# A hybrid decoder layer on eight cores: heavy units spread over the weight stream, values in one PSUM bank, the gate product from x and the unscaled output, and nine landing slots with three high buffers

## The chip, the cores and the metric

The kernel runs on the 8 cores of one Trainium2 chip, as one program; the cores exchange nothing. The metric is the device time of the slowest core in microseconds, median of several executions; the profile is of one execution, on its slowest core. Engines are called TensorE (PE in rows, PEld its weight loads), VectorE (DVE), ScalarE (ACT), GpSimd (POOL) and SyncE (SP, which issues all DMAs).

## The reference

One decoder layer on 256 tokens with 2048 features, all in float32:

```python
h = rms_norm(x, pre_norm_g)
q_a, k_a, v_a, z_a, f_a, q_b, k_b, v_b, z_b, g_a, g_b = split(h @ w_in)
log_f = log_sigmoid(f_a + b_forget)
y_a = forgetting_attention(q_a, k_a, v_a, log_f)      # 8 heads of 128, causal, decayed
y_a = (y_a * silu(z_a)) @ w_o_fox
y_b = sliding_window_sink_attention(rope(q_b), rope(k_b), v_b, sinks)  # 16 heads of 64, 2 kv
y_b = (y_b * silu(z_b)) @ w_o_swa
merged = sigmoid(g_a) * y_a + sigmoid(g_b) * y_b
x = x + rms_norm(merged @ w_out, post_norm_g)
x = x + sigmoid(x @ w_ple_gate) * (p @ w_ple)
```

## The kernel before

**Cores.** Core c holds 64 tokens of its own (`OWN`) and one half of the output columns. It computes keys and values for all 256 tokens, everything else for its own 64, and of the last two products only its half of the columns.

**Precision.** Each float32 matmul operand is split in two fp32r parts, high and low. Where the own tokens are the stationary operand (`both`, L880 and L881), high and low tokens stand side by side as 128 columns, and two matmuls per 128 features suffice: weights high and weights low, 512 columns each. Keys, values and forget-gate rows use `three` (L885 to L887): high x high, high x low, low x high.

**The weight stream.** All weights come as 123 units of 1 MB (128 partitions x 2048), loaded in one order by SyncE (L395) into a ring of `RING` = 8 slots of `w_st`. A load into a slot waits until TensorE has finished the unit that lay there (`unit_done`). ScalarE writes the high part of a unit (`w_high`, L477) into one of `PARTS` = 4 buffers `w_hi`, once the unit that used the buffer is done; VectorE then subtracts it to get the low part (`w_low`, L624) into `w_lo`, which has one buffer per slot. Both run `LEAD` = 3 units ahead of TensorE. The first and last unit are split in four columns (L474, L620). From the last output product on (`FIRST_LATE`) three units' high parts go to memory that has come free, and their splits are placed by hand among the norm's operations.

**Order.** `CHUNKS` is the order of the products; a chunk is 4 units (`UNITS_OF` lists the others). A light unit is 8 matmuls of 512 columns. Heavy units are the keys `ka` (8), `kb` and `vb` (48 matmuls of 256 columns each), and the values `va`: two chunks of four units with 24 matmuls of 512 columns, in two PSUM banks, each unit alternating with a light one. The keys come one after each four light units, units 4 to 49; the values are units 60 to 66 and 74 to 80. Then follow yb, ya, 16 output units (98 to 113), `ple` (114) and 8 gate units (115 to 122).

**Tasks.** What lies between units (evacuations from PSUM, folds that add the two halves of a product and turn it to feature-major with 8 small matmuls, L943, scores, exponentials, values, norms) is placed by `_place(u, task, n)` into `AFTER[u]`. Each engine walks the same list in order: TensorE after unit u, ScalarE with the high split of unit u+3 ahead of the tasks of u, VectorE with the low split of u+3 behind them. An engine's queue is in order, so a task that waits holds up all behind it.

**The start.** The own tokens, unit 0, a small input, unit 1, the residual tokens `xr` and then the rest are loaded. ScalarE and VectorE split the residual tokens in two halves of 8 tiles (`rest_split`, L594 and L850) with the splits of unit 2 between. GpSimd adds the own squares pairwise (L443), and computes the rotary angles (L410 to L429). The residual squares (L544) are summed by TensorE in 64 one-column matmuls (L949) behind unit 4.

**The end.** The output is evacuated, folded, squared and multiplied by the norm's gain (`out_g`); the squares' sums (L949 on `sc`), mean (L653), power -0.5 on GpSimd (L459), a diagonal and a matmul (L955) give the norm's row; then `x_new = out_g * row + x` in four steps (L819, L821), its high and low parts (L583, L825) and the gate units, which wait for them (`xn_ready`).

Of the kernel before, what the change touches and what calls it, by code (L numbers as in the profile page):

```python
# [7 lines left out]
F32 = mybir.dt.float32  # L8
# [9 lines left out]
P = 128  # L18
# [18 lines left out]
N = 512  # L37
# [14 lines left out]
CHUNKS = [("qb", 0), ("kb", 0), ("qb", 1), ("vb", 0), ("zb", 0), ("ka", 0), ("zb", 1), ("ka", 1), ("ga", 0), ("ka", 2),  # L52
# [3 lines left out]
CHUNKS += [("out", _n) for _n in range(D_MODEL // N)]  # L56
CHUNKS += [("ple", 0)]
CHUNKS += [("gate", _n) for _n in range(D_HALF // N)]
LAST_OUT, LAST_GATE = ("out", D_MODEL // N - 1), ("gate", D_HALF // N - 1)
UNITS_OF = {"kb": 1, "vb": 1, "ka": 1, "ple": 1, "yb": 2, "ya": 2}  # L60
BANKS_OF = {"va": 2, "ple": 2}

UNITS, FIRST, LAST, BANK = [], {}, {}, {}
_bank = 0
for _c in CHUNKS:
    _c = _c if isinstance(_c, list) else [_c]
    for _j in range(UNITS_OF.get(_c[0][0], 4)):
        for _what, _n in _c:
            if _j == 0:
                FIRST[_what, _n] = len(UNITS)  # L70
                BANK[_what, _n] = _bank
                _bank += BANKS_OF.get(_what, 1)
            LAST[_what, _n] = len(UNITS)
            UNITS.append((_what, _n, _j))
# [5 lines left out]
RING = 8  # L80
PARTS = 4
LEAD = 3
LATE = 3

FIRST_LATE = LAST[LAST_OUT] + PARTS + 1


AFTER = {}


def _place(u, task, n):
    AFTER.setdefault(u, []).append((task, n))


for (_what, _n), _u in sorted(LAST.items(), key=lambda item: item[1]):
    if (_what, _n) == LAST_OUT:


        _tiles = KT // CT
        _place(_u, "evacuate", (_what, _n))  # L100
        _place(_u, "split", _u + 2)
        for _task in ("fold", "out_gain", "out_sums", "out_mean"):
            _place(_u, _task, (_what, _n))
        _place(_u, "split", _u + 3)
        _place(_u, "split_high", _u + 4)
        _u += 1
        _place(_u, "evacuate", ("ple", 0))
        _place(_u, "out_scale", 0)
        for _i in range(GATES):
            _place(_u, "fold", ("e", _i))  # L110
        for _i in range(_tiles + 1):
            if _i < _tiles:
                _place(_u, "new_sum", _i)
                _place(_u, "new_high", _i)
            if _i:
                _place(_u, "new_low", _i - 1)
            if _i == 1:
                _place(_u, "split_high", _u + 4)
        for _i in range(2):
            _place(_u, "split_low", _u + 3 + _i)  # L120
        for _i in range(5, U_END - _u):
            _place(_u, "split", _u + _i)
# [3 lines left out]
    elif _what in FOLDED:  # L126
        _place(_u, "evacuate", (_what, _n))
        _place(_u + (1 if _what == "ya" else 2), "fold", (_what, _n))
        if _what in ("zb", "za"):
            _place(_u + 3, "silu", (_what, _n))  # L130
        if _what == "out":
            _place(_u + 3, "out_gain", (_what, _n))
            _place(_u + 4, "out_sums", (_what, _n))
        if _what == "gate":
            _place(_u + 3, "result", (_what, _n))
        if _what == "ya":
            for _i, _task in enumerate(("merge", "merged_high", "merged_low")):
                _place(_u + 2 + (_i + 1) // 2, _task, _n)
    elif _what != "ple":
        _place(_u, "evacuate", (_what, _n))  # L140
_place(1, "rest_square", 0)
_place(4, "rest_sums", 0)
_place(4, "masks", 0)
_place(5, "small_split", 0)
_place(7, "trig", 0)
_place(8, "rest_spread", 0)
for _n in range(FOX_HEADS):
    _place(LAST["ka", _n] + 1, "ka_scale", _n)
# [1036 lines left out]
```

## Time and profile before

| | us |
|---|---|
| median of 3 runs | 441.44 |
| the three runs | 441.44, 439.23, 455.36 |
| the profiled execution | 438.29 |
| its span on the slowest core (core 1) | 436.5 |
| spans of the 8 cores | 429.3 to 436.5 |
| mean granted clock of the 8 cores | 0.940 to 0.963 |
| DMA | 132.11 MB, mean 303 GB/s |

A row of a stretch gives, for a window in us from the span's start, the busy time of each engine with the count of instructions in brackets, the granted clock of TensorE as a share of 2.4 GHz, the busy share of the 16 DMA engines, and GB/s. A row of the timeline is start, duration, engine, line, operation, output and inputs, and in square brackets the idle time before it with what ended it. Matmuls are pipelined: their pace is read from start to start, not from their durations. A row of a wait is its total, its count and its longest.

### The profile page before, as it was taken

How to read it: one execution, taken by the hardware profiler on the slowest of the kernel's cores; microseconds unless marked ns; L12 is line 12 of the kernel's file. 1: busy time of each engine (PE TensorE's matmuls, PEld its weight loads, DVE VectorE, ACT ScalarE, POOL GpSimd, SP SyncE). 2: the span in 40 equal slices, each digit the busy share in tenths (PEclk: the TensorE clock that was granted, in tenths of full speed). 3: DMA queues.
4: the chain of work that ended last, by engine and by line, in shares of the span. 5: the costliest groups of instructions: out<-in, count | busy, mean ns of one | idle time of the engine just before them, and what ended most of it. 6: DMA issues, size and time to landing. Idle time of an engine off the chain costs nothing.

```text
span 436.5 us, 5429 instructions; the slowest of 8 cores (429.3 to 436.5 us)
## 1 busy us (share of the span) xinstructions
PE 389.3 (89%) x2104; PEld 320.6 (73%) x2104; DVE 332.9 (76%) x309; ACT 294.9 (68%) x288; POOL 36.0 (8%) x33
## 2 busy tenths in 40 slices
PE   0649999899999999999989999999998796988696
PEld 0428988688888789889867788877886675866574
DVE  2889184889878988887977649865698887877694
ACT  4587165877867866886766559643987676767571
POOL 4299100020000000000000010000000000000200
PEclk9867699999999999999999999999999986999689
DMA  7999766989999999999999999997699999999930
GB/s 201 340 341 335 264 192 209 327 273 303 334 330 332 330 315 321 336 342 336 333 349 336 342 311 327 340 335 276 230 312 333 347 337 320 348 345 340 332 126 24
DMA packets 19033, 132.11 MB, mean 303 GB/s; under 512 B 2112, under 2 KB 2624, under 8 KB 3392
## 3 DMA queue, kind: packets, MB, share of 16 engines
q1 hardware_dynamic: 19008, 131.76, 90.6%
q8 instruction: 17, 0.28, 0.4%
q14 instruction: 8, 0.07, 0.1%
HBM read 131.49 MB, written 0.26 MB: 302 GB/s over the span
## 4 chain that ended last, share of the span: by engine, by line
PE 59%; issue 27%; DMA 7%; DVE 4%; ACT 1%; SPq 1%; POOLq 1%; POOL 0%; DVEq 0%; ACTq 0%
PE acc L880 14%; PE acc L881 13%; PE acc L885 7%; DMA w_st<-w_stream 7%; PE acc L886 7%; PE acc L887 7%; PE tp L943 4%; PE tp L949 2%; DVE w_lo L624 2%; PE sc L965 1%; DVE stationary L850 1%; ACT w_hi L477 1%; PE tp L1038 1%; PE yv L992 1%; PE sc L975 1%
## 5 line engine op out<-in xcount | busy, mean ns | idle before, releaser
L624 DVE TENSOR_TENSOR w_lo<-w_st,w_hi 128x2048 fp32r<-128x2048 f32 x118 | 270.8, 2311 | 46.4 <-ACT w_hi L477 45.9
L477 ACT ACTIVATE w_hi<-w_st 128x2048 fp32r<-128x2048 f32 x118 | 223.3, 1913 | 51.5 <-DMA w_st<-w_stream 33.6
L880 PE MATMUL acc<-w_hi,stationary 128*128 128x512 f32 x340 | 147.4, 434 | 31.5 <-DVE w_lo L624 14.1
L881 PE MATMUL acc<-w_lo,stationary 128*128 128x512 f32 x352 | 146.7, 417 | 0.0
L880 PEld LDWEIGHTS acc<-w_hi,stationary 128*128 128x128 f32 x340 | 68.9, 203 | 52.9 <-issue 20.7
L881 PEld LDWEIGHTS acc<-w_lo,stationary 128*128 128x128 f32 x352 | 71.2, 202 | 14.9
L885 PE MATMUL acc<-stationary,w_hi 128*128 128x256 f32 x160 | 45.6, 285 | 0.0
L886 PE MATMUL acc<-stationary,w_hi 128*128 128x256 f32 x160 | 45.1, 282 | 0.0
L887 PE MATMUL acc<-stationary,w_lo 128*128 128x256 f32 x160 | 45.0, 281 | 0.0
L943 PEld LDWEIGHTS tp<-fold,chunk 128*128 128x128 f32 x256 | 34.6, 201 | 9.7 <-issue 7.5
L943 PE MATMUL tp<-fold,chunk 128*128 128x64 f32 x256 | 34.2, 280 | 5.2 <-issue 5.2
L885 PEld LDWEIGHTS acc<-stationary,w_hi 128*128 128x128 f32 x160 | 30.6, 191 | 1.2 <-issue 0.8
L886 PEld LDWEIGHTS acc<-stationary,w_hi 128*128 128x128 f32 x160 | 30.5, 191 | 0.2
L887 PEld LDWEIGHTS acc<-stationary,w_lo 128*128 128x128 f32 x160 | 30.5, 191 | 0.0
L885 PE MATMUL acc<-w_hi,stationary 128*128 128x512 f32 x64 | 25.8, 403 | 1.4 <-DVE w_lo L624 1.4
L880 PE MATMUL acc<-w_hi,yT 128*128 128x512 f32 x64 | 26.6, 416 | 0.0
L881 PE MATMUL acc<-w_lo,yT 128*128 128x512 f32 x64 | 26.0, 406 | 0.0
L886 PE MATMUL acc<-w_lo,stationary 128*128 128x512 f32 x64 | 25.3, 395 | 0.0
L887 PE MATMUL acc<-w_hi,stationary 128*128 128x512 f32 x64 | 25.3, 395 | 0.0
L455 POOL COPY log_f_rows<-log_f 128x256 f32<-128x256 f32 x4 | 4.3, 1085 | 231.7 <-PE sc L978 197.1
L495 ACT ACTIVATE kaT<-acc 128x256 f32<-128x256 f32 x8 | 3.1, 384 | 20.8 <-PE acc L887 20.8
L885 PEld LDWEIGHTS acc<-w_hi,stationary 128*128 128x128 f32 x64 | 12.0, 188 | 5.3 <-DVE w_lo L624 1.9
(160 smaller groups left out, 324.8 us busy)
## 6 DMA issues: line engine op xcount, KB each, us to landing
w_st<-w_stream SPq DMA_DIRECT2D x121, 1024.0 KB, 11.4
w_st<-w_stream SPq DMA_DIRECT2D x4, 512.0 KB, 11.8
xr<-x_rest SPq DMA_DIRECT2D x1, 1536.0 KB, 15.3
own_sb<-x_own SPq DMA_DIRECT2D x1, 538.5 KB, 4.7
small_sb<-small SPq DMA_DIRECT2D x1, 256.0 KB, 9.7
out_y<-gated SPq DMA_DIRECT2D x2, 128.0 KB, 1.7
values_mem<-w_f SPq DMA_DIRECT2D x1, 64.0 KB, 18.7
p_sb<-p_own SPq DMA_DIRECT2D x1, 64.0 KB, 20.0
```

The source lines that it names most:

```text
L477: act.activation(high(u), w_st[:, u % RING, :], ACT.Copy).then_inc(hi_ready, 1)
L624: dve.tensor_tensor(w_lo[:, u % RING, :], w_st[:, u % RING, :], high(u).bitcast(F32), ALU.subtract).then_inc(lo_ready, 1)
L850: dve.scalar_tensor_tensor(out=h_low[:, k, OWN:SEQ], in0=xr[:, k, :], scalar=gain_sb[:, 0, k:k + 1], in1=h_high[:, k, OWN:SEQ].bitcast(F32 ...
L880: pe.matmul(out_, lhs, high(u, cols), start=start, stop=False)
L881: return pe.matmul(out_, lhs, w_lo[:, u % RING, cols], start=False, stop=stop)
L885: pe.matmul(out_, lhs[0], rhs[0], start=start, stop=False)
L886: pe.matmul(out_, lhs[0], rhs[1], start=False, stop=False)
L887: return pe.matmul(out_, lhs[1], rhs[0], start=False, stop=stop)
L943: r_ = pe.matmul(out_[:, i * OWN:(i + 1) * OWN], src[:, i * P:(i + 1) * P], fold[:, :], start=True, stop=True)
L949: r_ = pe.matmul(out_, src[:, k, :], ones[:, 0:1], start=(k == 0), stop=(k == KT - 1))
L965: r_ = pe.matmul(sc[a * OWN:(a + 1) * OWN, 0:SEQ], qbT[rows, p, :], kbT[rows, p // (SWA_PAIRS // SWA_KV), :], start=True, stop=True)
L975: pe.matmul(sc[:, 0:SEQ], log_f_rows[:, t, :, :].rearrange("p a s -> p (a s)"), neg_tri[:, t, :], start=(t == 0), stop=False)
```

## The change

1. **Order.** `CHUNKS` becomes `LIGHT`, the order of the light products, and `HEAVY`, which puts 18 heavy units at fixed positions, 1 to 77, mostly four to six light units apart. The key unit `kb` moves to position 1. `ple` moves ahead of the outputs (unit 98); outputs are 99 to 114, gates 115 to 122.
2. **Values.** Four chunks of 256 value columns, two units each; a unit holds 8 feature tiles. Both token halves lie in one bank, and a unit has 48 matmuls of 256 columns.
3. **Gate.** The gate's stationary operand is x and out_g side by side (64 + 64 columns), high and low apart (`gT`), with `three` instead of `both`: 12 matmuls of 512 per unit instead of 8. The norm's row is applied at the evacuation, as scale 1 on the x rows and the norm's factor on the other 64; the fold adds them. The gate units no longer wait for x_new.
4. **Buffers.** `RING` 9, `PARTS` 3, `LEAD` 2; no late high parts in other memory.
5. **Lists.** `AHEAD` is the list that ScalarE and VectorE walk; tasks of ya and out may stand one step earlier in it than in TensorE's `AFTER`.
6. **Start.** The residual tokens are loaded ahead of unit 1; all of them are split after the splits of unit 1 and ahead of those of unit 2. GpSimd adds the residual squares pairwise too, and TensorE needs two one-column matmuls (behind unit 7). The angles are computed on one 256-column half, the cosine's derived from it.

```diff
-RING = 8
-PARTS = 4
-LEAD = 3
-LATE = 3
+RING = 9
+PARTS = 3
+LEAD = 2
+LIGHT = [("qb", 0), ("qb", 1), ("qa", 0), ("zb", 0), ("ga", 0), ("zb", 1), ("qa", 1), ("gb", 0), ("za", 0), ("ga", 1), ("gb", 1),
+         ("yb", 0), ("za", 1), ("ga", 2), ("yb", 1), ("gb", 2), ("ga", 3), ("yb", 2), ("gb", 3), ("yb", 3), ("ya", 0), ("ya", 1),
+         ("ya", 2), ("ya", 3), ("ple", 0), ("out", 0), ("out", 1), ("out", 2), ("out", 3), ("gate", 0), ("gate", 1)]
+HEAVY = {1: ("kb", 0, 0), 5: ("ka", 0, 0), 9: ("vb", 0, 0), 13: ("ka", 1, 0), 18: ("va", 0, 0), 19: ("va", 0, 1),
+         25: ("ka", 2, 0), 30: ("ka", 3, 0), 37: ("va", 1, 0), 38: ("va", 1, 1), 44: ("ka", 4, 0), 50: ("ka", 5, 0),
+         56: ("va", 2, 0), 57: ("va", 2, 1), 63: ("ka", 6, 0), 69: ("ka", 7, 0), 76: ("va", 3, 0), 77: ("va", 3, 1)}
...
+    if _what == "out":
+        _last = _n == D_MODEL // N - 1
+        _place(_u, "evacuate", (_what, _n), 1)
+        _place(_u + 1, "fold", (_what, _n), 1)
+        _place(_u + 1, "out_gain", (_what, _n), 1)
+        _place(_u + 1, "out_high", _n, 1)
+        _place(_u + 1, "out_low", _n, 1)
+        _place(_u + 2, "out_sums", (_what, _n), 1)
+        if _last:
+            _place(_u + 2, "out_mean", 0)
+            _place(_u + 4, "out_scale", 0)
+            for _i in range(D_MODEL // N):
+                _place(_u + 4 + (_i + 1) // 2, "new_sum", _i)
...
-_place(4, "rest_sums", 0)
+_place(3, "small_split", 0)
 _place(4, "masks", 0)
-_place(5, "small_split", 0)
-_place(7, "trig", 0)
+_place(6, "trig", 0)
+_place(7, "rest_sums", 0)
 _place(8, "rest_spread", 0)
+_place(LAST["gb", D_MODEL // N - 1] + 2, "x_split", 0)
...
+            sp.dma_start(xr[:, :, :], x_rest).then_inc(rest_loaded, 16)
             for u in range(1, U_END):
...
             def w_high(u):
-                if PARTS <= u < FIRST_LATE:
+                if u >= PARTS:
                     act.wait_ge(unit_done, u - PARTS + 1)
-                elif u >= FIRST_LATE + LATE:
-                    act.wait_ge(unit_done, u - LATE - PARTS + 1)
...
+                elif what == "gate":
+                    pe.wait_ge(x_ready, 1)
+                    pe.wait_ge(og_ready, j + 1)
+                    for i in range(UK):
+                        if u == U_END - 1:
+                            pe.wait_ge(lo_ready, splits(u) + i + 1)
+                        k = UK * j + i
+                        r_ = three(bank(what, n)[:, :], [gT[:, k, a, :, :] for a in range(2)], parts(u, slice(i * N, (i + 1) * N)),
+                                   k == 0, k == KT - 1)
...
+                    for i in range(VK):
+                        k = VK * j + i
                         for t in range(NT):
-                            r_ = three(bank(what, n, t)[:, :], [h_[:, k, t * P:(t + 1) * P] for h_ in (h_high, h_low)],
-                                       parts(u, slice(i * N, (i + 1) * N)), k == 0, k == KT - 1)
+                            r_ = three(bank(what, n)[:, t * VN:(t + 1) * VN], [h_[:, k, t * P:(t + 1) * P] for h_ in (h_high, h_low)],
+                                       parts(u, slice(i * VN, (i + 1) * VN)), k == 0 and t == 0, k == KT - 1 and t == NT - 1)
...
-            w_high(2)
             rest_split(1)
             for u in range(U_END):
-                if u + LEAD < LAST[LAST_OUT] + 2:
+                if u + LEAD < U_END:
                     w_high(u + LEAD)
-                for what, n in AFTER.get(u, ()):
+                for what, n in AHEAD.get(u, ()):
                     task(what, n)
```

## Rows read from the trace of the kernel before

**Rows 1.** Stretches of core 1: busy us by engine, then clock, DMA share, GB/s.

```profile
23.00:60.00 37.00, 30.19 (x158) 26.57 (x159) 24.17 (x24) 21.94 (x23) 21.09 (x12) 0.68 0.85 284
60.00:100.00 40.00, 38.06 (x239) 32.43 (x238) 31.54 (x35) 30.31 (x32) 2.39 (x1) 1.00 0.85 270
100.00:207.00 107.00, 107.00 (x720) 91.72 (x719) 90.66 (x91) 80.14 (x89) 0.00 (x0) 1.00 0.99 328
...
231.00:306.00 75.00, 75.00 (x355) 59.67 (x354) 52.18 (x43) 44.12 (x38) 1.95 (x3) 1.00 0.96 322
306.00:320.00 14.00, 14.00 (x81) 12.05 (x80) 10.47 (x10) 13.91 (x15) 0.00 (x0) 1.00 0.79 257
320.00:404.00 84.00, 71.55 (x341) 56.10 (x340) 69.35 (x47) 60.12 (x48) 0.00 (x0) 0.94 1.00 336
404.00:418.00 14.00, 9.83 (x34) 7.97 (x32) 9.94 (x18) 9.82 (x12) 2.52 (x1) 0.63 0.98 344
418.00:436.50 18.50, 14.21 (x69) 11.44 (x67) 12.46 (x12) 6.42 (x10) 0.00 (x0) 0.96 0.06 20
```

**Rows 2.** Waits of the DMA queue: total us, times, longest.

```profile
SPq L395 <- PE acc L881: 241.9, 96, 12.0
SPq L395 <- PE acc L887: 105.7, 18, 7.0
```

**Rows 3.** The page: engines over the whole span, and the costliest groups.

```profile
PE 389.3 (89%) x2104; PEld 320.6 (73%) x2104; DVE 332.9 (76%) x309; ACT 294.9 (68%) x288; POOL 36.0 (8%) x33
...
L624 DVE TENSOR_TENSOR w_lo<-w_st,w_hi 128x2048 fp32r<-128x2048 f32 x118 | 270.8, 2311 | 46.4 <-ACT w_hi L477 45.9
L477 ACT ACTIVATE w_hi<-w_st 128x2048 fp32r<-128x2048 f32 x118 | 223.3, 1913 | 51.5 <-DMA w_st<-w_stream 33.6
L880 PE MATMUL acc<-w_hi,stationary 128*128 128x512 f32 x340 | 147.4, 434 | 31.5 <-DVE w_lo L624 14.1
```

**Rows 4.** TensorE timeline: neighbouring matmuls of 512 columns, of 256, and at lower clock.

```profile
190.69 0.40 PE L881 MATMUL acc<-w_lo,stationary 128*128 128x512 f32 x1
190.92 0.40 PE L880 MATMUL acc<-w_hi,stationary 128*128 128x512 f32 x1
...
195.35 0.28 PE L887 MATMUL acc<-stationary,w_lo 128*128 128x256 f32 x1
195.47 0.28 PE L885 MATMUL acc<-stationary,w_hi 128*128 128x256 f32 x1
...
368.10 0.63 PE L881 MATMUL acc<-w_lo,stationary 128*128 128x512 f32 x1
368.53 0.63 PE L880 MATMUL acc<-w_hi,stationary 128*128 128x512 f32 x1
```

**Rows 5.** ScalarE timeline: evacuation of the last values, and of the last gate chunk.

```profile
306.09 1.27 ACT L502 ACTIVATE values_mem<-acc,r_col 128x512 f32<-128x512 f32 x2 [5.32 <-PE acc L887]
...
431.17 0.60 ACT L488 ACTIVATE chunk<-acc 128x512 f32<-128x512 f32 x1 [3.39 <-PE acc L881]
```

**Rows 6.** Timeline behind the key unit that ends at 156.1, and one load wait.

```profile
156.10 0.39 ACT L495 ACTIVATE kaT<-acc 128x256 f32<-128x256 f32 x1 [3.03 <-PE acc L887]
...
158.00 1.00 PE L943 MATMUL tp<-fold,chunk 128*128 128x64 f32 x8
...
159.27 4.49 DVE L624 TENSOR_TENSOR w_lo<-w_st,w_hi 128x2048 fp32r<-128x2048 f32 x2 [1.05 <-ACT w_hi L477]
...
220.21 1.91 ACT L477 ACTIVATE w_hi<-w_st 128x2048 fp32r<-128x2048 f32 x1 [1.66 <-DMA w_st<-w_stream]
```

**Rows 7.** Timeline of the first 55 us: single rows of VectorE, GpSimd and TensorE.

```profile
6.67 3.88 POOL L443 TENSOR_TENSOR chunk<-chunk 128x512 f32<-128x512 f32 x4 [5.02 <-ACT chunk L597]
...
26.87 4.46 DVE L850 SCALAR_TENSOR_TENSOR stationary<-xr,own_sb,stationary 128x192 fp32r<-128x192 f32 x8
...
43.76 8.76 PE L949 MATMUL tp<-ones,gates 128*64 128x1 f32 x64
...
52.55 0.33 DVE L653 TENSOR_SCALAR r_col<-tp 64x1 f32<-64x1 f32 x2 [9.80 <-PE tp L949]
```

More of the change, by code:

```diff
@@ L447, in _ @@
             angles()
+            pool.wait_ge(rest_square, 1)
+            add_pairs(rest_sq, 4)
             t_read(pool, ("rest_sums", 0))
@@ L533, in task @@
             def task(what, n):
[L534 to L536 removed]
+                if what == "evacuate":
                     evacuate(*n)
@@ L734, in task @@
             def task(what, n):
-                if what in ("split", "split_low"):
-                    w_low(n)
-                elif what == "rest_sums":
+                if what == "rest_sums":
                     dve.wait_ge(t_done, T_INDEX[what, n] + 1)
@@ L901, in unit @@
                     take_bank(what, n, BANKS_OF.get(what, 1))
-                if what in FOLDED:
+                if what in FOLDED and what != "gate":
                     if what in PROJECTED:
@@ L1015, in task @@
                     t_free(pe, (what, n))
-                    pe.wait_ge(rest_square, 1)
-                    sums(t_bank((what, n))[OWN:P, 0:1], rest_sq[:, :, 0:P - OWN])
-                    sums(t_bank((what, n))[:, 1:2], rest_sq[:, :, P - OWN:REST]).then_inc(t_done, 1)
+                    pe.wait_ge(pair_sums, 8)
+                    pe.matmul(t_bank((what, n))[OWN:P, 0:1], rest_sq[:, 0, 0:P - OWN], ones[:, 0:1], start=True, stop=True)
+                    pe.matmul(t_bank((what, n))[:, 1:2], rest_sq[:, 0, P - OWN:REST], ones[:, 0:1], start=True,
+                              stop=True).then_inc(t_done, 1)
                 elif what == "rest_spread":
@@ L1064, in task @@
                     pe.wait_ge(out_square, n[1] + 1)
-                    sums(sc[0:OWN, 0:1], out_sq, range(n[1] * CT, (n[1] + 1) * CT)).then_inc(sums_done, 1)
+                    sums(sc[OWN:P, 0:1], out_sq, range(n[1] * CT, (n[1] + 1) * CT)).then_inc(sums_done, 1)
                 elif what == "out_scale":
                     pe.wait_ge(diagonal_ready, 2)
-                    spread(yv[:, 0:OWN], diagonal[0:OWN, :]).then_inc(out_spread, 1)
+                    pe.matmul(yv[:, 0:OWN], ones[OWN:P, :], diagonal[OWN:P, :], start=True, stop=True).then_inc(out_spread, 1)
                 elif what == "scores":
@@ L1106, in stream @@
             units.append(cut(features(columns_[:, n * N:(n + 1) * N])[rows], UK))
-        elif what in PROJECTED + ("va",):
+        elif what == "va":
+            c = COLUMN[what] + n * VN
+            units.append(cut(features(w_in[:, c:c + VN])[j * VK * P:(j + 1) * VK * P], VK))
+        elif what in PROJECTED:
             c = COLUMN[what] + n * N
```

208 lines of the change are left out of this document (91 added, 117 removed), and 3 rows, old and new, of the table CHUNKS.

## Prediction

> **What bounds the kernel now.** I read the stretches first [rows 1]. From 100 to 306 us TensorE has no idle time in the busy sums (107.00 of 107, 75.00 of 75), while the DMA engines are at 0.96 to 0.99: two resources run side by side there. From 320 to 404 DMA is at 1.00 and TensorE at 71.55 of 84, so loads set the pace. From 23 to 100 neither is full: DMA 0.85, TensorE's granted clock 0.68 in the first part. From 306 to 320 DMA falls to 0.79, and from 418 to the end it is at 0.06, which is work after the last landing. Then the waits of the DMA queue [rows 2]: its issue line L395 waited 241.9 + 105.7 us for TensorE's unit ends, so a load starts when a slot comes free. Then the groups by line [rows 3]: a low split costs VectorE 2.29 us, a high split ScalarE 1.91, 118 times each. Last, TensorE's real pace, from one start to the next [rows 4]: 0.23 us for 512 columns, 0.11 to 0.12 for 256, and 0.43 for 512 at the lower level of the clock (1.2 instead of 2.4 GHz). A light unit (8 matmuls of 512) is thus 1.87 us, a heavy one (48 of 256, or 24 of 512) 5.6. A load of 1.0486 MB at the 336 to 344 GB/s of the full stretches takes 3.08 us.
>
> So the end can be written as P + D + E: P is when the last heavy unit ends (unit 80, at 306.1, [rows 5]) and lets load 88 go; D is from there to the last landing (418.0, from the DMA share in [rows 1]), 111.9 for 35 loads; E is 18.5. The sum is 436.5, the span.
>
> **D and E.** With nine slots the last heavy unit, now 77, releases load 86: 37 loads instead of 35, so D = 111.9 + 2 x 3.08 = 118.1. That TensorE keeps up is needed: a gate unit grows from 8 matmuls to 12, 2.8 us at the full clock, which the 3.08 of a load still covers; 45 units with their folds, splits and merges are some 119 us of VectorE's queue against D + the last unit's 7, so the cover is only about 6 us. E shrinks: today TensorE stands from 404 to 413 behind the norm's sums, the power on GpSimd and x_new, and then has eight gate units left. After, a gate unit needs only x and the unscaled output, so it follows its load. Unit 121 lands 3.1 before the last, is split in 0.2 + 1.91 + 2.29, and needs 2.8: it ends 4.1 after the last landing; unit 122 needs 2.8 more, and evacuation to store is 5.3 as now (431.17 to 436.5, [rows 5]). E = 4.1 + 2.8 + 0.2 + 5.3 = 12.5 (11 to 19: no gain if the gates queue up). The 16 stationary splits of x and output are a few VectorE operations of about 0.42, in slots that waited for loads: nothing.
>
> **P, work.** Up to unit 77 the new order holds the same 18 heavy units, but three light ones and one fold (0.9 with its gap, [rows 6]) fewer than up to unit 80 now: 3 x 1.87 + 0.9 = 6.5 less. The values' eight heavy units are now 48 matmuls of 256 columns instead of 24 of 512; by [rows 4] 2 x 0.117 = 0.234, so nothing is lost (ends: 0, and 1 us for all eight). The weight loads double, but at 0.19 us they overlap as they do for the keys today.
>
> **P, start.** The 64 one-column matmuls of rest_sums cost 8.8 us [rows 7], VectorE stood 9.80 behind them [rows 7], and the next unit ran at 0.43 per matmul, 1.5 more. They become two matmuls behind adds on GpSimd. Against that, unit 1 is now a key unit, which needs all residual tokens split: ScalarE takes w1 first (lands about 19, since the tokens are sent ahead of it), then the sixteen parts; VectorE's two halves take 3.1 and 4.5 (the second by [rows 7]), so the key unit starts near 32 instead of 37, but it ends near 40 with two units behind it. rest_square stands on ScalarE behind the evacuation of that key unit, and the third-next high split behind rest_square: 0.4 + 2.8 + 1.9 + 2.3 = 7.4 against 3.8 of matmuls, a stall of 3.6. Further waits: 1.1 behind small_split, 1.9 for rest_spread, 2.0 for rotate_q. Followed step by step, unit 13 ends at about 91.0 with 4 heavy and 10 light done; today unit 14 ends at 91.8 with 3 and 12, that is 1.9 less work. The gain is 0.8 + 1.9 = 2.7 (ends: 10 gained, 4 lost).
> The pair adds of the residual squares are 2880 columns on GpSimd; the 960 of the own squares took 3.88 [rows 7], so about 11.6 us, done by 55, before they are wanted at 60. The second half of VectorE's split of the tokens took 4.46 for 8 instructions with GpSimd at work. I charge VectorE nothing for the adds, because it has idle time there; if its splits there stretch in the same measure, by 1.4 times, five of them lose 4 us, inside the ends above.
> The Trainium skill (SBUF — State Buffer, Who interferes with whom) says that a VectorE instruction with two SBUF inputs contends with a GpSimd instruction that reads SBUF. By that rule the pair adds would block VectorE's subtractions outright, and the start would give back its whole gain; the 4.46 agrees in direction.
>
> **P, a DMA wait that goes.** Around 207 to 223 TensorE had used up the loads (the high split waited 1.66 for one, [rows 6]); two such gaps cost TensorE 0.9 and 1.7, 2.6 in all. Spread heavy units keep it behind the loads there: 2.6 less.
>
> **P, three high buffers.** This is the term against. A high split of unit u+3 may start only when unit u is done, and then needs ScalarE's evacuation 0.39 and split 1.91 ([rows 6] shows the first after a key unit), and VectorE's 2.2 (back to back). TensorE has only u+1 and u+2 to cover it: 3.7 us if both are light, where today three units (5.6) cover it. After a heavy unit VectorE has been idle and must then deliver all but one of the light units that follow and the next heavy. For a gap of five: 2.4 + 4 x 2.22 + 2.6 of other VectorE work = 13.9 (the 2.6 is an estimate: VectorE's 332.9 [rows 3] less 283 for 123 splits leaves 50, about half of it between units 13 and 77, over ten gaps). There are ten gaps of 4 to 6 light units between 13 and 77, five on average, and 14 heavy units: 10 x 13.9 + 14 x 5.6 = 217.4. TensorE alone needs 14 x 5.6 + 50 x 1.87 + 64 x 0.5 = 204 (0.5 for folds and scores per unit: 107 us of [rows 1] hold 7 heavy and 27 light units, 89.7, the rest over 34). The difference is 13 us. Ends: 0, if other queue slack hides it, and 28, if ScalarE's exponentials, copies and evacuations lengthen the loop of every triple of light units by 1 us more. I take 13: the trace shows VectorE at 90.66 of 107 with the cover of three, so with heavy units idle it cannot catch up for nothing.
>
> **Sum.** P = 306.1 - 6.5 - 2.7 - 2.6 + 13 = 307.3. P + D + E = 307.3 + 118.1 + 12.5 = 437.9 against 436.5. Around the span the profiled execution has 1.8 (438.29), so 439.7; the median of the runs is 441.44, 0.72% above that execution, which makes 442.9, say 443. A measurement of this kernel tells about 2% from no change: 432.6 to 450.3.
>
> **Rivals.**
> A. The gaps cost nothing: VectorE gets ahead because score work is thinner than I spread it. Then P is 294, and the time 13 less, 430. For it: from 231 to 306 VectorE has only 52.18 of 75 [rows 1]. Against: that was with four buffers and values alternating with light units.
> B. Slower: the loop over three high buffers binds in every light stretch, not only after heavy units. Place: units 13 to 77; price 28 instead of 13, so 458; from 20 us on it is slower by over 2%. For it: after the key unit that ended at 156.1 the low split of its successor by four was ready at 161.5, and 5.4 us [rows 6] is more than two light units with their tasks (4.7). Against: spread over three units it adds only fractions.
> C. The clock. TensorE waits for loads in the outputs, and the stretch 404 to 418 of [rows 1] had a granted clock of 0.63 after its idle time, with 0.43 per matmul [rows 4]. A gate unit of 12 is then 5.1 us, over the load's 3.08; if all eight ran so, 8 x 2.0 = 16 and a time of 459; one or two of them, 3 us. The 5 us of unbroken work before today's gates return to the full clock speak for the small case.
> The Trainium skill (TensorE: Matmul & The Clock Gate, HAM oscillation — how this bites in real kernels) describes bursts of matmuls between waits for DMA that start at the low clock each time. By that rule C would be the whole 16 us; 360 to 370 in today's outputs agrees for a few matmuls only.
>
> **How the numbers follow.** Forecast 0.50, A with a better start 0.25, B 0.17, C 0.08. The likeliest gives 443. For 8 in 10 I reach down to A, 430, and up to the near part of B and C, 455. Faster by over 2%: 0.25; within: 0.50; slower: 0.25.
>
> **What would show it.** Right: DMA share near 0.85 to 0.95 until about 307 and 1.00 after; TensorE's wait for the low split at L880 grows from 14.1 us [rows 3] by 10 or more, with ScalarE's high split waiting for TensorE; rest_sums a single short pair; last landing near 425; 12 to 13 us after it; no stop before the gates. Wrong: VectorE's idle time behind heavy units without a wait of TensorE after them (A); waits of TensorE in each light unit (B); 0.43 per matmul in the gates (C); values' matmuls slower than 0.12; TensorE stopped again ahead of the gates for out_high and out_low.

## The result and the profile after

The changed kernel takes 505.22 us (median of 4 runs, 503.88 to 506.04); the kernel before took 448.40 beside it (4 runs, 439.23 to 472.16). The ratio is 1.147, 95% interval 1.140 to 1.154, taken against the 441.44 and 439.23 among the four of the kernel before: slower, and far outside 430 to 455. The profiled execution has a span of 503.0 on its slowest core (core 7; all eight: 497.1 to 503.0). In some executions of any of these kernels the cores of one die show a lower granted clock than the others and take longer (455.36 and 472.16 of the kernel before are such): they are left out of the ratios, and such dies of the distances below.

The stretches of the kernel after, cut at the ends of units 77, 97 and 114; columns as in [rows 1]:

```profile
13.00:100.00 87.00, 58.68 (x334) 50.08 (x333) 51.19 (x62) 43.56 (x49) 23.73 (x19) 0.78 0.81 261
100.00:324.00 224.00, 211.91 (x1360) 178.52 (x1359) 168.39 (x157) 149.14 (x151) 6.36 (x4) 1.00 0.92 298
324.00:394.00 70.00, 54.12 (x238) 42.21 (x237) 48.38 (x33) 43.61 (x38) 0.00 (x0) 0.91 0.96 310
394.00:466.00 72.00, 55.82 (x210) 43.90 (x210) 41.62 (x26) 38.09 (x33) 0.00 (x0) 0.73 0.73 237
466.00:503.00 37.00, 28.43 (x129) 22.16 (x128) 21.70 (x26) 16.56 (x17) 2.65 (x1) 0.93 0.08 30
```

In the heavy stretch (units 14 to 77) TensorE stands for 12 us, where it stood 2 of 214 before (212.27 busy from 91.8 to 306.1), and it ends at 324, not 307. Then comes what I had not forecast at all: from 394 to 466, in the outputs, TensorE works 55.82 of 72 at a granted clock of 0.73, while DMA, which I wanted at 1.00, is at 0.73 too. Nobody is full there: engines wait for each other.

Waits of the DMA queue, answering to [rows 2], then the page's groups, answering to [rows 3]:

```profile
SPq L381 <- PE acc L879: 262.8, 94, 8.5
SPq L381 <- PE acc L885: 141.9, 18, 23.8
```

```profile
L622 DVE TENSOR_TENSOR w_lo<-w_st,w_hi 128x2048 fp32r<-128x2048 f32 x121 | 277.0, 2312 | 66.8 <-ACT w_hi L468 66.1
L468 ACT ACTIVATE w_hi<-w_st 128x2048 fp32r<-128x2048 f32 x121 | 228.0, 1908 | 41.5 <-PE acc L879 14.1 <-PE acc L885 13.4 <-DMA w_st<-w_stream 7.7
L878 PE MATMUL acc<-w_hi,stationary 128*128 128x512 f32 x320 | 142.8, 446 | 42.8 <-DVE w_lo L622 32.8 <-DVE w_lo L618 9.8
```

Loads now wait for unit ends 57 us longer (404.7 against 347.6). The splits cost what they did (2312 and 1908 ns). What ScalarE's high split waits for has turned round: 33.6 us for loads and 17.7 for TensorE's units before, 7.7 and 27.5 now. And TensorE's light units wait 32.8 us for the low splits of whole units where it was 14.1 (the 9.8 for those of the first and last unit, L618, were 11.4). The circle is closed: TensorE waits for VectorE, VectorE for ScalarE, ScalarE for TensorE.

The values' matmuls, which answer to [rows 4], are as forecast, one every 0.12 us:

```profile
178.02 0.28 PE L883 MATMUL acc<-w_hi,stationary 128*128 128x256 f32 x1
178.13 0.29 PE L884 MATMUL acc<-w_lo,stationary 128*128 128x256 f32 x1
```

**A stop behind a key unit** (timeline of after; it answers to [rows 6]):

```profile
212.61 0.38 ACT L492 ACTIVATE kaT<-acc 128x256 f32<-128x256 f32 x1 [5.65 <-PE acc L885]
212.89 0.41 ACT L576 ACTIVATE yT<-y 128x256 fp32r<-128x256 f32 x1
...
213.33 0.42 DVE L796 TENSOR_TENSOR yT<-y,yT 128x256 fp32r<-128x256 f32 x1 [5.53 <-ACT yT L576]
...
214.20 2.28 DVE L622 TENSOR_TENSOR w_lo<-w_st,w_hi 128x2048 fp32r<-128x2048 f32 x1
...
216.54 0.50 PE L878 MATMUL acc<-w_hi,stationary 128*128 128x512 f32 x1 [1.88 <-DVE w_lo L622]
```

Unit 44 has just ended. ScalarE, idle for 5.65 us, evacuates it and does small tasks of the heads; its split for unit 47, which needed the buffer of unit 44, starts at 214.83. But TensorE stops 1.88 us for unit 46, whose high part had long been there: VectorE's low split of 46 (at 214.20) stands behind the tasks of step 44, one of which waits for ScalarE behind the evacuation. So behind this heavy unit the cover is not two light units, as I had it, but unit 45 alone. The term that holds such stops is the one that I priced at 13 us in all.

**A stop in the outputs** (timeline of after, between units 103 and 104):

```profile
415.39 1.00 PE L948 MATMUL tp<-fold,chunk 128*128 128x64 f32 x8
416.43 0.38 ACT L516 ACTIVATE out_sq<-tp 128x256 f32<-128x256 f32 x1 [1.37 <-PE tp L948]
416.85 0.42 DVE L801 TENSOR_TENSOR out_g<-tp,own_sb 128x256 f32<-128x256 f32 x1 [3.47 <-ACT out_sq L516]
...
417.75 0.43 DVE L809 TENSOR_TENSOR stationary<-out_g,stationary 128x256 fp32r<-128x256 f32 x1 [0.48 <-ACT stationary L582]
418.10 6.69 DVE L622 TENSOR_TENSOR w_lo<-w_st,w_hi 128x2048 fp32r<-128x2048 f32 x3
420.44 0.80 PE L878 MATMUL acc<-w_hi,stationary 128*128 128x512 f32 x1 [4.04 <-DVE w_lo L622]
421.03 0.63 PE L879 MATMUL acc<-w_lo,stationary 128*128 128x512 f32 x1
421.45 0.63 PE L878 MATMUL acc<-w_hi,stationary 128*128 128x512 f32 x1
```

Read VectorE: it idles 3.47 us until TensorE's fold and ScalarE's square are through, does out_gain and out_low, and only then begins the low split of unit 104, for which TensorE is standing already. Three splits follow in one run: they had been kept back. The list that the diff calls AHEAD put these tasks, which need the end of unit u+1, into the slot of unit u, in front of the split for u+2. After the 4.04 us TensorE restarts at the lower of its levels: 0.59 us to the second matmul and then 0.42 to 0.43 from start to start, where it ran at 0.23.

The Trainium skill (TensorE: Matmul & The Clock Gate, HAM oscillation — how this bites in real kernels) describes bursts of matmuls between waits for loads that start at the low clock each time. The row at 420.44 agrees, though its wait is for a split. After the stop of 0.81 us before 413.44, in the same trace, the second matmul came 0.34 us behind the first and the next ones 0.23.

### The profile page after: what moved, and what is told of

It is laid out like the page before. It is cut to its first block, busy times and chain, and to the rows that moved or that the text cites. A ratio compares the mean times of both kernels' runs of the same rounds, so it can differ in the third digit from the quotient of the medians.

```text
span 503.0 us, 5781 instructions; the slowest of 8 cores (497.1 to 503.0 us)
## 1 busy us (share of the span) xinstructions
PE 412.2 (82%) x2268; PEld 338.9 (67%) x2268; DVE 337.5 (67%) x310; ACT 296.6 (59%) x293; POOL 37.9 (8%) x37
## 4 chain that ended last, share of the span: by engine, by line
PE 58%; DVE 22%; ACT 10%; issue 6%; DMA 3%; SPq 0%; ACTq 0%; DVEq 0%
DVE w_lo L622 18%; PE acc L878 12%; PE acc L879 10%; PE acc L883 9%; PE acc L884 8%; PE acc L885 8%; ACT w_hi L468 6%; PE tp L948 5%; DMA w_st<-w_stream 3%; PE tp L1044 1%; PE sc L954 1%; PE sc L980 1%; ACT chunk L485 1%; DVE gates L684 1%; PE sc L970 0%
## 5 line engine op out<-in xcount | busy, mean ns | idle before, releaser
L622 DVE TENSOR_TENSOR w_lo<-w_st,w_hi 128x2048 fp32r<-128x2048 f32 x121 | 277.0, 2312 | 66.8 <-ACT w_hi L468 66.1
L468 ACT ACTIVATE w_hi<-w_st 128x2048 fp32r<-128x2048 f32 x121 | 228.0, 1908 | 41.5 <-PE acc L879 14.1
L878 PE MATMUL acc<-w_hi,stationary 128*128 128x512 f32 x320 | 142.8, 446 | 42.8 <-DVE w_lo L622 32.8
L879 PE MATMUL acc<-w_lo,stationary 128*128 128x512 f32 x320 | 135.6, 424 | 0.0
L878 PEld LDWEIGHTS acc<-w_hi,stationary 128*128 128x128 f32 x320 | 65.9, 206 | 69.3 <-DVE w_lo L622 43.4
L879 PEld LDWEIGHTS acc<-w_lo,stationary 128*128 128x128 f32 x320 | 66.3, 207 | 13.1
L883 PE MATMUL acc<-stationary,w_hi 128*128 128x256 f32 x160 | 48.8, 305 | 20.5 <-issue 17.5
L883 PE MATMUL acc<-w_hi,stationary 128*128 128x256 f32 (+1 forms) x160 | 50.3, 314 | 4.9 <-DVE w_lo L622 4.9
L884 PE MATMUL acc<-w_lo,stationary 128*128 128x256 f32 (+1 forms) x160 | 49.3, 308 | 0.0
L885 PE MATMUL acc<-w_hi,stationary 128*128 128x256 f32 (+1 forms) x160 | 49.2, 308 | 0.0
L883 PEld LDWEIGHTS acc<-stationary,w_hi 128*128 128x128 f32 x160 | 32.8, 205 | 23.6 <-issue 18.5
L884 PE MATMUL acc<-stationary,w_hi 128*128 128x256 f32 x160 | 47.0, 294 | 0.0
L878 PE MATMUL acc<-w_hi,yT 128*128 128x512 f32 x64 | 29.5, 461 | 13.8 <-DVE w_lo L622 13.6
L883 PEld LDWEIGHTS acc<-w_hi,stationary 128*128 128x128 f32 x160 | 30.5, 190 | 8.2 <-DVE w_lo L622 6.3
L885 PEld LDWEIGHTS acc<-w_hi,stationary 128*128 128x128 f32 x160 | 30.6, 191 | 1.6
L884 PEld LDWEIGHTS acc<-w_lo,stationary 128*128 128x128 f32 x160 | 30.6, 191 | 1.4
L485 ACT ACTIVATE chunk<-acc 128x512 f32<-128x512 f32 x14 | 8.2, 595 | 34.5 <-PE acc L879 34.5
```

The costliest lines, as they stand in the source:

```text
L468: act.activation(high(u), w_st[:, u % RING, :], ACT.Copy).then_inc(hi_ready, 1)
L485: act.activation(chunk[:, f % FOLD_RING, :], bank(what, n, i)[:, :], ACT.Copy, scale=scale).then_inc(evacuated, 1)
L622: dve.tensor_tensor(w_lo[:, u % RING, :], w_st[:, u % RING, :], high(u).bitcast(F32), ALU.subtract).then_inc(lo_ready, 1)
L878: pe.matmul(out_, lhs, high(u, cols), start=start, stop=False)
L879: return pe.matmul(out_, lhs, w_lo[:, u % RING, cols], start=False, stop=stop)
L883: pe.matmul(out_, lhs[0], rhs[0], start=start, stop=False)
```

## The experiments

All but two take the changed kernel apart; those two change the kernel before. "Distance" below is the median span of the slowest core of each undisturbed die, less the same of the kernel before run beside it (433.1 to 434.4). Ends of units in the profiled executions, us (before, unit 80 is the last heavy one, in the others unit 77, and unit 13 is a light one with two heavy units ahead of it instead of three):

```
unit   before  after  early tasks off  four high  both   content at "both"
13       86.2  100.4       99.6          96.0     95.7   key unit
77      291.4  324.3      323.6         302.6    302.3   last heavy
83      312.8  340.1      339.4         316.2    316.0   same work done as before
97      352.3  393.8      382.3         361.8    358.9   last ya
114     404.5  465.8      434.2         411.8    414.3   last output
122     431.1  497.6      461.2         439.8    439.8   last gate
```

**No early tasks.**

```diff
-    AHEAD.setdefault(u - ahead, []).append((task, n))
+    AHEAD.setdefault(u, []).append((task, n))
```

> The changed kernel with one edit: ScalarE and VectorE walk the same list as TensorE, so no task of ya or out stands a step early. Theory Q (the early tasks: VectorE waits for the fold behind unit u+1 before it may split unit u+2, so TensorE stands about 5 us in each of four ya chunks and about 7 in each of four out chunks, and its clock falls behind each stop): units 90 to 122 take about 110 us instead of 142, the time falls from 505 to about 460. Rival T (three high buffers are too few everywhere): the stops stay, the time stays within 2% of 505. Rival G (the gates of 12 matmuls and the clock): the same, as nothing of them is touched.

469.75 us (468.45 to 470.13), ratio 1.077 (1.073 to 1.081), span 466.7: 36 us of the 65 come back, all but 0.7 of them behind unit 77: 10.8 in units 78 to 97 (the tasks of yb and ya), 20.1 in units 98 to 114 (those of the outputs) and 4.8 in the gates.

**Four high buffers, eight slots.**

```diff
-RING = 9
-PARTS = 3
-LEAD = 2
+RING = 8
+PARTS = 4
+LEAD = 3
```

(and the splits of unit 2 ahead of the loop.) The buffer and the lead go together in this edit and in every one below; neither was changed without the other.

> The changed kernel with 8 landing slots, 4 high buffers and splits 3 units ahead, as before the change; the early tasks stay. Theory Q: the stops of ya and out shrink by one light unit each (1.9 us at full clock, about 3 with the clock), eight times, 15 to 25 us; the stretch of heavy units gains 13 us by my prediction's term; about 470. Rival T: all of the loss goes, about 445.

447.75 us (447.00 to 451.41), ratio 1.030 (1.021 to 1.039).

**Both.**

> Both edits: no early tasks, 8 slots, 4 high buffers, splits 3 ahead. What is left over the kernel before is the order of heavy units, the start, the values in one bank and the gate. Theory Q with the 13 us for three buffers: 10 to 15 us below e1_no_ahead, about 446. If three buffers cost nothing in the heavy stretch: the same as e1_no_ahead or 3 us over it, for the slot that it loses.

447.67 us (447.01 to 450.08), ratio 1.028 (1.022 to 1.034), span 445.2, distance 11.8. So the early tasks cost nothing with four buffers and a lead of three, and 36 us with three and two: the two costs do not add, the one makes the other. Its stretches, cut at the same units:

```profile
13.00:96.00 83.00, 57.95 (x337) 50.93 (x336) 53.70 (x63) 45.73 (x51) 23.80 (x19) 0.79 0.79 259
96.00:302.00 206.00, 205.95 (x1354) 178.68 (x1353) 167.66 (x157) 148.74 (x151) 8.68 (x4) 1.00 0.95 318
302.00:359.00 57.00, 49.43 (x239) 39.47 (x238) 46.00 (x32) 43.11 (x36) 0.00 (x0) 0.97 1.00 335
359.00:414.00 55.00, 46.72 (x208) 35.94 (x207) 44.34 (x28) 40.22 (x34) 0.00 (x0) 0.88 1.00 346
```

TensorE works 205.95 of 206 in the heavy stretch, DMA is back at 1.00 behind it, and ScalarE's high split waits 36.0 us for loads again, near the 33.6 of the kernel before. TensorE's waits, first of after, then without early tasks, then of both (total, times, longest; L622 and L623 are the split of a whole unit):

```profile
PE acc L878 <- DVE w_lo L622: 46.4, 25, 5.1
...
PE acc L883 <- DVE w_lo L622: 7.8, 6, 4.0
```

```profile
PE acc L878 <- DVE w_lo L622: 31.2, 25, 5.1
...
PE acc L883 <- DVE w_lo L622: 4.4, 6, 1.3
```

```profile
PE acc L880 <- DVE w_lo L623: 5.9, 7, 2.5
PE acc L885 <- DVE w_lo L623: 3.3, 1, 3.3
```

Waits for whole-unit splits are 54.2 us, 35.6 and 9.2. The step from 54.2 to 35.6 is 19 of the 36 us; the clock is most of the rest, by this estimate. The 640 light matmuls that end in L878 and L879 take 446 and 424 ns in after, 426 and 406 without early tasks: 320 x 20 + 320 x 18 ns = 12 us of busy time, which by the ratio of the paces (0.20 us between starts for 0.23 us busy) is some 10.6 us of time.

**Early tasks kept, but the low split ahead of them on VectorE.**

```diff
             for u in range(U_END):
-                for what, n in AHEAD.get(u, ()):
-                    task(what, n)
                 if u + LEAD < U_END:
                     w_low(u + LEAD)
+                for what, n in AHEAD.get(u, ()):
+                    task(what, n)
```

> The changed kernel with VectorE's low split of unit u+2 put ahead of the tasks of step u instead of behind them; ScalarE's order and the early tasks stay. Theory Q: VectorE is no longer held by the fold, but ScalarE's high split of u+3 still stands behind its own early tasks, so each stop of ya nearly goes (ScalarE's task there waits little) and each stop of out falls from about 7 to about 3.5 us: 503 goes to about 475. Rival T: no change over 1%.

495.06 us (one execution), span 493.3, where I had expected 475: 10 of the 36 us. In two parts: units 77 and 122 end at 332.4 and 487.7, so the heavy stretch lost 8 us, and what lies behind unit 77 gained 18. The edit moves all of VectorE's tasks behind the low split, not only the early ones. The page's groups of this kernel:

```profile
L622 DVE TENSOR_TENSOR w_lo<-w_st,w_hi 128x2048 fp32r<-128x2048 f32 x121 | 278.4, 2323 | 127.6 <-ACT w_hi L468 127.5
L468 ACT ACTIVATE w_hi<-w_st 128x2048 fp32r<-128x2048 f32 x121 | 227.4, 1906 | 31.9 <-PE tp L948 15.3 <-DMA w_st<-w_stream 7.9 <-PE acc L885 7.1
```

VectorE's split now stands first and waits 127.5 us for ScalarE's. The same early tasks stand in ScalarE's queue between the high splits of u+2 and u+3, and wait for the end of u+1 (15.3 us for folds): of two units of lead one is gone on each queue, and mending VectorE's leaves ScalarE's. The converse, ScalarE's alone, was not tried.

**Three high buffers in the kernel before**, with its own order and tasks, and nine slots; and the same with eight slots.

> The kernel before, its own order of units and its own tasks, with nothing changed but the buffers: nine landing slots, three high buffers, splits two units ahead. Theory (the loss of the high buffer is a cost of its own, and the early tasks multiply it): like the 22 us between three and four buffers without early tasks, so unit 80 ends near 325 instead of 306 and the time is 455 to 462 against about 437 undisturbed; no 36 us more in the late stages, since this kernel has no early tasks in front of the splits. Rival 1 (the cost comes from the new order of the heavy units, which the three buffers meet badly): under 8 us, 437 to 445. Rival 2 (three buffers cost the late stages as well, whatever stands in front of the splits): over 475.

> As the run before it, but with eight landing slots, so that only the high buffer is gone. If the ninth slot gives what the form P + D + E says (one load of 3.08 us is in the box earlier), this is 3 us slower than with nine slots; if TensorE's queue and not the loads sets the end of the heavy stretch, the two agree within 1 us; if the ninth slot carries the deeper stalls, 6 us or more.

Distances 13.8 and 17.2 (9 and 6 dies). Both theories of the first missed: 14 us is over the rival's 8 and under the 18 to 25 I wanted. The missing high buffer, with the shorter lead, is worth 17.2 in the old order, and the ninth slot gives 3.4 back, near the 3.08 of one load. In the new order the same exchange costs 21.5 (466.7 less 445.2). With nine slots, the heavy stretch (92 to 322 of core 7) shows the same sign as in after, TensorE 10 us short of full:

```profile
92.00:322.00 230.00, 219.78 (x1239) 177.14 (x1239) 170.40 (x152) 150.09 (x145) 1.95 (x3) 1.00 0.93 304
```

**The start.** Four variants of "both": the squares of the residual tokens ahead of the key unit's evacuation; the first heavy units at 4 and 6 instead of 1 and 5; the residual sums as 64 matmuls on TensorE, with no adds on GpSimd; and the first two together.

```diff
-_place(1, "rest_square", 0)
+_place(0, "rest_square", 0)
```

> Base is e3_both. The residual squares on ScalarE stand one step earlier, ahead of the evacuation of the key unit kb, so they and GpSimd's pair adds run while the residual tokens are split. Theory W (ScalarE's queue: squares behind that evacuation delay the split of units 4 and 5): unit 8 ends 2 to 4 us earlier than in e3_both (63.8), the end 2 to 4 us earlier. Theory C (GpSimd's adds slow VectorE wherever they lie): VectorE's token splits take over 10 us instead of 7.9, the key unit starts later, nothing is gained.

> Base is e3_both. The key unit kb stands at position 4 behind four light units and ka0 at 6, the rest as it is. If the wait of TensorE for all residual tokens at position 1 (13.7 to 31 us) is what the start lost: TensorE does three light units in it, unit 13 ends about 4 us earlier than 95.7, and the end comes 3 to 5 us earlier. If not, the end stays within 1 us.

> Base is e3_both. The residual squares are summed by TensorE's 64 one-column matmuls behind unit 7 again, with no adds on GpSimd. Theory C (the adds cost VectorE 4 us between 43 and 54): VectorE's splits there are all 2.3 us, unit 7 ends 3 to 4 us earlier; the 64 matmuls then cost 4.5 to 8.8 us and the clock, so the end is 2 to 7 us later than e3_both. If the adds cost more than that, the end is earlier.

> Four high buffers, eight slots, no early tasks, and both edits of the start together: the squares of the residual tokens before the first evacuation, and the key unit as unit 4. Alone they brought 2.3 and 1.0 us. Theory (they take away the same stop behind the first key unit): together no more than the better one, 443 to 446. Rival (they add): 441 to 443.

Medians 444.50, 444.09 and 449.49 (one execution) for the first three; distances 8.0, 8.5, 13.8 (4 dies only) and, for the pair, 7.6, against 11.8. Each of the first two takes 3 to 4 us away and they do not add: one stop. It is this one, in after (ScalarE, VectorE and GpSimd, timeline):

```profile
40.26 2.77 ACT L540 ACTIVATE gates<-xr 128x3072 f32<-128x3072 f32 x1
42.93 3.69 ACT L468 ACTIVATE w_hi<-w_st 128x2048 fp32r<-128x2048 f32 x2
43.10 3.44 POOL L431 TENSOR_TENSOR gates<-gates 128x1536 f32<-128x1536 f32 x1 [6.35 <-ACT gates L540]
44.85 3.85 DVE L622 TENSOR_TENSOR w_lo<-w_st,w_hi 128x2048 fp32r<-128x2048 f32 x1 [8.69 <-ACT w_hi L468]
46.63 3.75 POOL L431 TENSOR_TENSOR gates<-gates 128x768 f32<-128x768 f32 x1
48.62 1.90 DVE L758 TENSOR_TENSOR w_f_pair<-values_mem,w_f_pair 128x128 fp32r<-128x128 f32 x1
...
50.46 1.14 POOL L431 TENSOR_TENSOR gates<-gates 128x384 f32<-128x384 f32 x1
50.65 3.09 DVE L622 TENSOR_TENSOR w_lo<-w_st,w_hi 128x2048 fp32r<-128x2048 f32 x1
51.68 2.52 POOL L431 TENSOR_TENSOR gates<-gates 128x192 f32<-128x192 f32 x1
```

And VectorE's short split in the variant without the adds:

```profile
45.46 0.28 DVE L757 TENSOR_TENSOR w_f_pair<-values_mem,w_f_pair 128x128 fp32r<-128x128 f32 x1
```

VectorE has been idle 8.69 us for a high split that stands behind the squares; in "both" the same idle time is 6.09, with the squares first 2.93. The four adds take 11.09 in all (I had 11.6), and while they run a split of 2.29 takes 3.85 and 3.09, and one of 0.28 takes 1.90: 1.56 + 0.80 + 1.62 = 4.0 us of VectorE, which I had charged at nothing. With the sums on TensorE these stretches go, but 64 one-column matmuls of 8.90 us come back in the adds' place:

```profile
56.01 8.90 PE L954 MATMUL tp<-ones,gates 128*64 128x1 f32 x64
```

The adds are thus the cheaper of the two, by about 2 us, and no more.

The Trainium skill (SBUF — State Buffer, Who interferes with whom) has VectorE with two SBUF inputs contend with a GpSimd instruction that reads SBUF, and calls it an exclusive lock. The single rows agree, instruction by instruction. The first add ends at 46.54 and the split that began under it at 48.70, 2.16 later, a little under its own length; the second ends at 50.38 and the short split at 50.52, 0.14 later; the third at 51.60 and the next split at 53.74, 2.14 later. The adds wait in turn: the second, begun at 46.63, has 1.68 of its 3.75 us left when the split ends at 48.70, and the fourth, of 192 columns, takes 2.52 but ends 0.46 behind the split. So a block lasts to the end of the one instruction that is running. The prediction had from this rule that the start would give back its whole gain, 2.7 us, and so it came: in "both" unit 13 ended 4.7 us later than forecast, and these 4.0 us of VectorE are a part of it: without the adds unit 7 ended at 56.1 instead of 61.3, ahead of the 64 matmuls.

**Gates with two matmuls instead of three** (the weights' high and low parts against the high part of x and output; the product with their low part is left out).

```diff
-                        r_ = three(bank(what, n)[:, :], [gT[:, k, a, :, :] for a in range(2)], parts(...), ...)
+                        r_ = both(bank(what, n)[:, :], gT[:, k, 0, :, :], u, slice(i * N, (i + 1) * N), k == 0, k == KT - 1)
```

> Base is e3_both. Leaves out part of the gate product: low parts of x and of the output times the weights, so a gate unit has 8 matmuls as before the change. If TensorE's 12 matmuls set the end (2.84 us per unit from 414 on, with eight units waiting): the end comes 8 x 0.94 = 7 us earlier or a little less, where VectorE's 2.3 per split and its x_new steps take over. If loads set the end: less than 2 us.

446.03 us, distance 8.0: 1.6 us by the medians, 3.8 by the distances (the dies spread over 439 to 445), so between the two; under the 8 x 0.93 = 7.5 us that it takes off TensorE.

**Output tasks one and two units later**, on top of the pair of start edits.

> As the run with both edits of the start, with the fold of the first three output chunks one unit later and their gain, split and sums two units later, as the kernel before places them. Theory (the stops of TensorE in the output and gate stages come from these tasks standing in front of the splits of the next units, and what is left of the loss after the buffers is there): the wait of 7 us at the second output chunks shrinks to under 3, and the end falls by 3 to 6 us, to 438 to 441. Rival (the tail is TensorE's own work and the norm's chain after the last output): under 1 us. Slower if the gates now wait for the split of the third chunk.

Distance 7.6, the same as without. The stops went as expected: unit 104 took 3.64 us instead of 6.70, 108 3.44 instead of 5.53, 109 2.75 instead of 4.52, and unit 114 ended at 405.4 instead of 408.0. But of these 2.6 us only 1.4 arrive at the end (unit 122 at 435.0 and 436.4), and in the distance nothing does. The eight gate units take 29.6 us instead of 28.4: 8 x 2.80, 4.2 of folds, sums and the norm's row, and 3.0 of idle time. From 400 on ScalarE's high splits wait 6.5 us for loads here and 6.0 in the pair's run, so the gates have caught up with the loads: outputs that end earlier find the gates' weights no earlier.

**The order of the heavy units**, on top of that: the last values' pair at 79 and 80; at 82 and 83; and, from unit 19, all heavy units where the kernel before has them.

> Four high buffers, eight slots, no early tasks, both edits of the start and the later output tasks; the last two units of values at 79 and 80, where the kernel before has its last, instead of 76 and 77. Theory (after the last heavy unit the loads set the pace, so each unit that it stands earlier takes a light unit of 1.87 us from P and adds a load of 3.08 us to D): 3 x 1.2 = 3.6 us faster than the same kernel with 76 and 77, whose span on an undisturbed die was 442. Rival (the total of TensorE's work sets the end, and the place of the last heavy unit is worth nothing): within 1 us.

> As the run before it, with the last two units of values at 82 and 83. Theory: another 3.6 us, 7.2 in all, which is the whole distance to the kernel before; less if the scores and the values' product of the last pair of heads come too close to the ya units, which need them. Rival: within 1 us of 76 and 77, or slower by the stop ahead of ya.

> As the first of these, but from unit 19 on the heavy units stand where the kernel before has them: keys every fifth unit up to 44, then fifteen light units, then the values' units alternating with light ones from 60 to 80. If spreading the heavy units is worth anything with four high buffers (fewer waits of TensorE for loads between 100 and 300, 2.6 us in the prediction), this is 2 to 3 us slower than the run with 79 and 80; rival: no difference, within 1 us, since the loads that TensorE catches up with once are given back elsewhere.

Distances 8.7, 9.0 and 9.0 (the second's ratio: 1.015, 1.006 to 1.025): nothing changes, and my theory of 3.6 us per three places falls. Spreading is worth nothing either, within the 1.4 us between 7.6 and 9.0. It does bring unit 83 to its end earlier, at 312.9 against 316.4 in the old places, but both end unit 97 within 1.2 us of each other (355.9, 357.1) and unit 122 within 0.5 (435.0, 435.5). The stretches show why: 50 to 100, 100 to 200 and 300 to 350, of the spread order (core 5 of the run with later output tasks) and then of the old one (core 7):

```profile
50.00:100.00 50.00, 45.64 (x266) 38.56 (x264) 31.04 (x33) 26.46 (x26) 2.98 (x2) 0.88 0.67 211
100.00:200.00 100.00, 100.00 (x688) 85.47 (x687) 79.01 (x94) 70.42 (x86) 4.00 (x3) 1.00 0.94 310
...
300.00:350.00 50.00, 44.53 (x199) 35.86 (x198) 39.88 (x26) 38.89 (x33) 0.00 (x0) 0.90 1.00 336
```

```profile
50.00:100.00 50.00, 45.31 (x270) 38.57 (x268) 31.60 (x36) 26.29 (x26) 2.80 (x2) 0.90 0.64 213
100.00:200.00 100.00, 100.00 (x668) 84.81 (x665) 86.00 (x94) 77.23 (x88) 0.31 (x1) 1.00 0.98 328
...
300.00:350.00 50.00, 46.79 (x261) 39.19 (x259) 39.28 (x26) 36.56 (x31) 0.00 (x0) 1.00 0.90 302
```

And of the kernel before (its DMA share from 100 to 200 is 0.99):

```profile
50.00:100.00 50.00, 48.06 (x279) 41.06 (x280) 37.62 (x45) 33.22 (x36) 3.15 (x2) 0.94 0.76 245
```

Loads idle either from 100 to 200 (0.94) or from 300 to 350 (0.90), 6 against 5 us: what one order saves, the other gets back. Both lose against the kernel before from 50 to 100, with 0.67 and 0.64 against 0.76, 4.5 to 6 us of loads.

No version ran faster than the kernel before.

## Why the prediction was wrong, by its own steps

The forecast for the span was 437.9, and it was 503.0, 65.1 more. In three parts:

- **"D and E ... the 16 stationary splits of x and output are a few VectorE operations of about 0.42, in slots that waited for loads: nothing."** This is the step that failed, with the sentence ahead of it that counts "45 units with their folds, splits and merges" as a sum of lengths: 36.3 of 65.1 (503.0 less 466.7), some 11 in ya and 25 from the outputs on. I priced the tasks by their length and looked at neither their place in the queue nor what they wait for. With a lead of two units, a task that waits for u+1 ahead of the split for u+2 takes away half of the lead, on ScalarE and VectorE both. "The cover is only about 6 us" was in my text, and I did not ask what empties it. No rival named this mechanism either; C named the clock, but in the gates (0.93 there) and not in the outputs (0.73), where it was a consequence of the stops, some 10 us. The sign that I had named for being wrong is there: TensorE starts nothing between the last outputs' fold (468.38 to 469.38) and 473.42, where the second gate unit begins; its low split stands behind out_high and out_low in VectorE's queue.
- **"Three high buffers", 13.** The mechanism was right, the place too (units 13 to 77), the size low. With the ninth slot (3.1) my sum had the exchange at 9.9; it is 21.5, 11.6 more. The stretch from the end of unit 13 to that of 77 took 223.9 against 206.6 with four buffers, so 17.3 for the 13; 4.7 lie ahead of unit 13, in a stretch for which I charged nothing. In the old order the whole exchange cost 13.8. Rival B's 28 was too much.
- **The rest**, four buffers and eight slots: my sum gives 437.9 - 13 + 3.1 = 428.0, "both" has 445.2, 17.2 more. Up to unit 13 it is 4.7 (95.7 for 91.0): the stop behind the squares, which I had seen and put at 3.6, is one price (with the squares first unit 13 ends at 91.6); the held splits (4.0), which I left "inside the ends", are the other, and the two overlap. From there to the end of unit 77 it took 206.6 for 203.3, 3.3 more. For the end, DMA's share of 0.04 after 426 puts the last landing at 426.7:

```profile
426.00:445.00 19.00, 14.84 (x71) 11.66 (x69) 10.22 (x19) 4.50 (x9) 0.00 (x0) 0.95 0.04 14
```

That makes D 124.4 for 121.1 and E 18.5 for 12.5. E is the upper end of my "11 to 19: no gain if the gates queue up". They do: in "both" the last output ends at 414.3, 12.4 us before the last landing, and TensorE then needs 25.5 us for the eight gate units, 8 x 2.80 and 3.1 of folds, sums and the norm's row.

Right were: the values' matmuls at no loss (0.12 per matmul), the key unit's end near 40 (39.98), the one short pair of rest_sums, full DMA after the heavy units wherever there are four buffers, and the ninth slot at one load. The adds at 11 us were luck: I scaled a row by its columns, and of the 11.09 about 4.5 was GpSimd waiting for VectorE, an estimate from the single rows. "The DMA wait that goes, 2.6" did go, and gave nothing at the end. "P + D" itself is also at fault there: it counts 3.08 us from the release of each load after the last heavy unit, which holds only if no load is queued then. In the kernel before DMA was at 0.79 from 306 to 320; with four buffers in the new order it is at 1.00 from 300 on, and moving the last pair by 3 or 6 places moved nothing.

Open stays why the start loses 4.5 to 6 us of loads from 50 to 100 even with both start edits: four heavy units stand among units 0 to 13 instead of two, and the residual tokens are sent and split earlier; neither was moved back alone. The values' layout was not tried by itself, and no part of the change but the buffers was tried in the kernel before.

## What to carry to other kernels

Price a task by what it waits for and by what stands behind it in its engine's queue, not by its length: operations of 0.42 us and the folds that they wait for cost 36 us here because they took half of a lead of two units. A buffer of the stage between two engines (high parts, 17 us for one, with its unit of lead) and a buffer of the stage behind DMA (slots, 3.4 us for one) are not worth the same, even at equal bytes; count what each covers in units of the consumer. And before a stage that ends on loads, count DMA's idle time up to there: an edit that only moves it saves nothing.

## What the runs showed of the hardware

- Stops of TensorE and the level it restarts at. In after, a stop of 4.04 us was followed by 0.43 us from start to start for a whole unit (420.44 to 423.59), and the next unit took 4.65 us; stops of 0.81, 1.88 and 2.08 us, behind dense matmuls, were followed by 0.34 and then 0.23. Length alone does not decide it: without early tasks one of 1.58 us, behind eight one-column matmuls, was followed by the low level too:

```profile
405.29 0.79 PE L878 MATMUL acc<-w_hi,stationary 128*128 128x512 f32 x1 [1.58 <-DVE w_lo L622]
405.88 0.63 PE L879 MATMUL acc<-w_lo,stationary 128*128 128x512 f32 x1
```

  A stop that ends so is paid twice. The granted clock was 0.73 from 394 to 466, and 0.88 to 0.93 in the same units with fewer stops.
- GpSimd's adds and VectorE's splits held each other up, one instruction at a time: a split of 2.29 us took 3.85 and 3.09, one of 0.28 took 1.90, and four adds took 11.09. With the key unit fourth, a split that began under the first add took 5.58 us.
- Sixty-four one-column matmuls took 8.90 us on TensorE, near the 8.76 of [rows 7]; with the sums moved to GpSimd, the kernel gained about 2 us, as they cost VectorE 4.0.
